# First feed-forward block of a two-block transformer: up product by Strassen's scheme, activations kept off chip, down product in two passes over token halves

**Profiler page.** One profiled execution on the slowest core, in us unless ns is written; L12 is line 12 of the kernel. 1 busy time (PEld: TensorE's weight loads), 2 busy tenths in 40 slices (PEclk: granted clock), 3 DMA queues, 4 the chain that ended last, 5 costly groups with the idle time before them and its releaser, 6 DMA issues. The chain is left out here.

```text
span 3216.6 us, 40246 instructions
## 1 busy us (share of the span) xinstructions
PE 2870.1 (89%) x15609; PEld 2465.3 (77%) x15609; DVE 2113.7 (66%) x3148; ACT 1178.8 (37%) x1678; POOL 830.0 (26%) x328
## 2 busy tenths in 40 slices
PE   4989999799999999998669667879998999999996
PEld 3879997697888888877547665779877878877885
DVE  7626774655455454655379886974534677779999
ACT  5424444222222222223256544651422344443331
POOL 1213331213233323342121531212113133322221
PEclk9989998799999999999879778999999999999998
DMA  6733333402111111111222432122111144456442
GB/s 231 262 115 73 73 77 128 159 26 73 40 53 39 53 51 41 51 53 50 63 72 88 134 78 57 45 72 103 40 40 60 55 161 151 159 195 226 150 148 79
DMA packets 133358, 307.53 MB, mean 96 GB/s; under 512 B 55060, under 2 KB 74007, under 8 KB 116935
## 3 DMA queue, kind: packets, MB, share of 16 engines
q1 hardware_dynamic: 128167, 287.82, 26.9%
q10 hardware_dynamic: 4320, 14.29, 1.3%
q0 software_dynamic: 704, 3.15, 0.3%
HBM read 236.14 MB, written 72.23 MB: 96 GB/s over the span
## 5 line engine op out<-in xcount | busy, mean ns | idle before, releaser
L1083 PE MATMUL psum<-h_hi,w_hl 128*128 128x512 f32 x1600 | 495.1, 391 | 8.6 <-POOL w_hl L1072 5.2
L453 PE MATMUL psum<-w_hl,h_hi 128*128 128x256 f32 (+1 forms) x1920 | 357.1, 289 | 28.7 <-POOL w_hl L416 14.5
L1083 PEld LDWEIGHTS psum<-h_hi,w_hl 128*128 128x128 f32 x1600 | 300.5, 188 | 73.2 <-POOL w_hl L1072 6.0
L453 PEld LDWEIGHTS psum<-w_hl,h_hi 128*128 128x128 f32 x1920 | 308.2, 198 | 30.5 <-issue 15.4
L416 POOL TENSOR_TENSOR w_hl<-w_raw,w_hl 128x2048 fp32r<-128x2048 f32 (+2 forms) x40 | 185.2, 4631 | 563.9 <-ACT w_hl L408 563.9
L1083 PE MATMUL psum<-h_lo,w_hl 128*128 128x512 f32 x800 | 312.0, 390 | 0.0
L1423 DVE TENSOR_TENSOR residual<-residual,psum 128x512 f32<-128x512 f32 x176 | 120.2, 687 | 275.1 <-PE psum L1100 275.0
L1072 POOL TENSOR_TENSOR w_hl<-w_raw,w_hl 128x2048 fp32r<-128x2048 f32 x36 | 181.0, 5028 | 441.6 <-ACT w_hl L1066 441.6
L453 PE MATMUL psum<-h_hi,w_hl 128*128 128x512 f32 (+1 forms) x864 | 256.3, 381 | 38.1 <-POOL h_lo L3357 18.7
L453 PE MATMUL psum<-w_hl,h_lo 128*128 128x256 f32 (+1 forms) x960 | 275.9, 287 | 0.0
L453 PEld LDWEIGHTS psum<-h_hi,w_hl 128*128 128x128 f32 x864 | 161.8, 194 | 69.1 <-POOL h_lo L3357 19.1
(11 more groups left out here) (447 smaller groups left out, 6603.6 us busy)
## 6 DMA issues: line engine op xcount, KB each, us to landing
w_raw<-in_w_up SPq DMA_DIRECT2D x38, 1024.0 KB, 5.0
ffn_a_raw<-ffn_operands SPq DMA_DIRECT2D x56, 512.0 KB, 3.8
ffn_operands<-ffn_ro SPq DMA_DIRECT2D x16, 1024.0 KB, 4.7
ffn_w_down<-in_w_down SPq DMA_DIRECT2D x16, 1024.0 KB, 5.9
ada_w<-in_w_ada ACTq DMA_DIRECT2D x26, 512.0 KB, 4.7
w_raw<-in_w_in_T SPq DMA_DIRECT2D x12, 1024.0 KB, 6.6
ffn_operands<-ffn_ro SPq DMA_DIRECT2D x16, 768.0 KB, 3.2
ada_w<-in_w_ada SPq DMA_DIRECT2D x22, 512.0 KB, 5.2
```

The lines of the kernel that those rows point to most:

```text
L453: mm = pe.matmul(out, lhs, rhs, start=t == 0 and p == 0, stop=t == KT - 1 and p == 2)
L1083: m = pe.matmul(k.bank[first_bank + b][:, :], w[:, t * CW + f * P:t * CW + (f + 1) * P], h[:, t, half * 512:half * 512 + 512], start=t == ...
```

**Timings so far.**

| | before |
|---|---|
| median of 3 runs | 3214.78 us (3214.15 to 3217.57) |
| profiled execution | 3218.41 us, span 3216.6 us |
| TensorE matmul busy | 2870.1 us (89%) |
| VectorE busy | 2113.7 us (66%) |
| ScalarE busy | 1178.8 us (37%) |
| GpSimd busy | 830.0 us (26%) |
| granted TensorE clock, mean | 0.942 of full speed |
| DMA | 307.53 MB, mean 96 GB/s |
| one load of 1,024 KB of up weights | 5.0 us from issue to landing (median) |

**Task.**

```python
D_MODEL, SEQ, D_FF, CONV_WIDTH = 1024, 1024, 2816, 3
...
def causal_depthwise_conv(u, w, b):
    S = u.shape[1]
    up = jnp.pad(u, ((0, 0), (CONV_WIDTH - 1, 0), (0, 0)))
    out = b
    for j in range(CONV_WIDTH):
        out = out + w[j] * up[:, j:j + S]
    return out
...
        h2 = modulate(rms_norm(x, g_norm2[l]), shift2, scale2)
        u = causal_depthwise_conv(h2 @ w_up[l], w_conv[l], b_conv[l])
        val, gte = jnp.split(u, 2, axis=-1)
        x = x + (1 + gate2[:, None, :]) * ((val * jax.nn.silu(gte)) @ w_down[l])
    return rms_norm(x, g_final)
...
    x = layer_norm(x, ln_emb_g, ln_emb_b)   # the second block begins with this
```

**Modification.** In the first feed-forward block, the first 3 of the 22 chunks keep the plain up product. The other 19 use Strassen's scheme (seven products of quarters in place of eight): each of the seven is 4 x 3 matmuls of 512 columns, and the four quarters of a chunk's result (value and gate, left and right tokens) come from seven additions on VectorE. The seven sums of token quarters are made once at the start; the four sums of weight quarters are made for each chunk. VectorE now makes all low parts; the first tap of the convolution moves from VectorE to ScalarE. The activations of each chunk are stored in HBM. The down product no longer alternates with the up product: it follows it, in two passes of 11 pairs of chunks, one for each half of the tokens, and sums all pairs in the eight PSUM banks, so the residual is added once per tile. The residual is stored in HBM at the start and loaded again during the first pass. The loops become unrolled code.

```diff
+UP_ORDER = (1, 6, 5, 7, 2, 3, 4)
...
+    G, PLAIN, H, PAD = NF1, 3, 512, 2
+    J = G // 2
...
+        def up_operand(g, p):
+            s = g % 2
+            return {1: weight(s, 0, 0), 2: weight(s, 1, 0), 3: weight(s, 1, 1), 7: weight(s, 0, 1),
+                    5: blocks(t1[:, :]), 6: blocks(t2[:, :]), 4: blocks(t4[:, :])}[p]
+
...
+                def keep(g):
+                    sp.wait_ge(mult, g + 1)
+                    sp.dma_start(a_kept[g, :, :], a[g % 2][:, :]).then_inc(stored[g % 2], 16)
+
+                def load_w(n):
+                    sp.dma_start(w_raw[n % 3][:, :, :].rearrange("p f n -> p (f n)"), w_down[n % J, :, :])\
+                      .then_inc(w_in[n % 3], 16)
+
+                def load_a(n):
+                    pair, half = n % J, n // J
+                    for s in range(2):
+                        sp.wait_ge(stored[s], 16 * (pair + 1))
+                    sp.dma_start(a_raw[n % 3][:, :, :], a_kept[2 * pair:2 * pair + 2, :, half * H:half * H + H]
+                                 .rearrange("f p n -> p f n")).then_inc(a_in[n % 3], 16)
...
-                def body(j):
-                    wt.load(sp, 0, 2 * j + 1, w_up[2 * j + 2, :, :])
-                    wt.load(sp, 1, j + 1, w_down[j, :, :])
-                    wt.load(sp, 0, 2 * j + 2, w_up[2 * j + 3, :, :])
...
+                for m in range(4):
+                    sp.dma_start(x_kept[:, 2 * m * D:2 * (m + 1) * D], k.x[:, 2 * m:2 * m + 2, :]
+                                 .rearrange("p a n -> p (a n)")).then_inc(x_saved, 16)
...
+                for g in range(PLAIN, G):
+                    sp.wait_ge(low_done, 7 * (g - PLAIN) + 7)
+                    if g + 2 < G:
+                        load_raw(g + 2)
+                    else:
+                        load_w(g + 2 - G)
+                    keep(g - 1)
+                sp.wait_ge(prod, nth(G - 1, 5) + 1)
+                for n in range(3):
+                    load_a(n)
+                sp.wait_ge(prod, all_up)
+                load_w(2)
+                keep(G - 1)
+                for n in range(3, V):
+                    sp.wait_ge(w_lo, n - 2)
+                    load_w(n)
+                    sp.wait_ge(a_lo, n - 2)
+                    load_a(n)
+                    if n < 7:
+                        m = n - 3
+                        sp.dma_start(k.x[:, 2 * m:2 * m + 2, :].rearrange("p a n -> p (a n)"),
+                                     x_kept[:, 2 * m * D:2 * (m + 1) * D]).then_inc(x_back[m], 16)
...
-                def body(j):
-                    g = j + 2
-                    up(2 * g)
-                    down(g - 1, range(8))
-                    up(2 * g + 1)
-                    down(g - 1, range(8, 16))
...
+                    o_hi, o_lo = (blocks(slot(n)[:, i, :]) for i in range(2))
+                    h_hi, h_lo = A[p]
+                    for t in range(4):
+                        for m, (w, h) in enumerate(((o_hi, h_hi), (o_lo, h_hi), (o_hi, h_lo))):
+                            mm = pe.matmul(k.bank[bank][:, :], w[:, t, :], h[:, t, :],
+                                           start=t == 0 and m == 0, stop=t == 3 and m == 2)
+                    mm.then_inc(prod, 1)
...
+                def down(n, tile):
+                    pair = n % J
+                    for half in range(2):
+                        for f in range(2):
+                            for m, (i, j) in enumerate(((0, 0), (1, 0), (0, 1))):
+                                mm = pe.matmul(k.bank[2 * tile + half][:, :], a_set[n % 3][:, j, f, tile * P:(tile + 1) * P],
+                                               w_set[n % 3][:, i, f, half * H:half * H + H],
+                                               start=pair == 0 and f == 0 and m == 0, stop=pair == J - 1 and f == 1 and m == 2)
...
+                for half in range(2):
+                    for pair in range(J - 2):
+                        n = half * J + pair
+                        operands_ready(n)
+                        for tile in range(4):
+                            if n == 0 and tile == 2:
+                                pe.wait_ge(dve_out, all_up)
+                            if half and pair == 0:
+                                pe.wait_ge(dn_out, added(tile))
+                            down(n, tile)
+                    n = half * J + J - 2
+                    operands_ready(n)
+                    operands_ready(n + 1)
+                    for tile in range(4):
+                        down(n, tile)
+                        down(n + 1, tile)
...
+                    for i in range(2):
+                        act.activation(u[:, i, :], raw[:, i, PAD:PAD + S], ACT.Identity, scale=cw[:, g, i, 2:3],
+                                       bias=cw[:, g, i, 3:4]).then_inc(tapped, 1)
...
+                def w_upper(n):
+                    act.wait_ge(w_gated, 2 * n + 2)
+                    if n < 2:
+                        act.wait_ge(prod, nth(G - 1, 7) + 1)
+                    elif n == 2:
+                        act.wait_ge(prod, all_up)
+                    else:
+                        act.wait_ge(pair_mm if (n - 3) % J < J - 1 else bank_mm, n - 2 - (n - 3) // J if (n - 3) % J < J - 1 else 8)
+                    act.activation(w_set[n % 3][:, 0, :, :], w_raw[n % 3][:, :, :], ACT.Copy).then_inc(w_hi, 1)
+
+                def a_upper(n):
+                    act.wait_ge(a_in[n % 3], 16 * (n // 3 + 1))
+                    act.activation(a_set[n % 3][:, 0, :, :], a_raw[n % 3][:, :, :], ACT.Copy).then_inc(a_hi, 1)
...
-                def group(j):
-                    g = j + 1
-                    wt.split_lo(pool, 0, 2 * g)
-                    wt.split_lo(pool, 0, 2 * g + 1)
-                    wt.split_lo(pool, 1, g + 1)
-                    a_part(2 * g, 0)
-                    a_part(2 * g + 1, 1)
...
+                        dve.tensor_tensor(blocks(t1[:, :]), weight(s, 0, 1), weight(s, 0, 0), ALU.subtract).then_inc(t_done, 1)
+                        dve.wait_ge(t_done, at + 1)
+                        dve.tensor_tensor(weight(s, 0, 1), weight(s, 1, 1), weight(s, 0, 1), ALU.subtract)\
+                           .then_inc(t_done, 1)
+                        dve.tensor_tensor(blocks(t2[:, :]), weight(s, 1, 1), blocks(t1[:, :]), ALU.subtract)\
+                           .then_inc(t_done, 1)
...
+                def lower(g, p):
+                    if g < G:
+                        n = nth(g, p)
+                        dve.wait_ge(op_hi, n + 1)
+                        dve.tensor_tensor(blocks(slot(n)[:, 1, :]), up_operand(g, p),
+                                          blocks(slot(n)[:, 0, :]).bitcast(F), ALU.subtract).then_inc(low_done, 1)
...
+                    dve.tensor_tensor(to, k.bank[bank + b][:, :], add[:, :], ALU.add).then_inc(dve_out, 1)
...
+                            dve.scalar_tensor_tensor(out=u[:, i, :], in0=raw[:, i, j:j + S], scalar=cw[:, g, i, j:j + 1],
+                                                     in1=u[:, i, :], op0=ALU.mult, op1=ALU.add)\
+                               .then_inc(partly if j else conved, 1)
...
+                def gate_w(n):
+                    if n < V:
+                        dve.wait_ge(w_in[n % 3], 16 * (n // 3 + 1))
+                        for f in range(2):
+                            dve.tensor_tensor(w_raw[n % 3][:, f, :], w_raw[n % 3][:, f, :], grow[:, :], ALU.mult)\
+                               .then_inc(w_gated, 1)
+
+                def w_lower(n):
+                    dve.wait_ge(w_hi, n + 1)
+                    dve.tensor_tensor(w_set[n % 3][:, 1, :, :], w_raw[n % 3][:, :, :],
+                                      w_set[n % 3][:, 0, :, :].bitcast(F), ALU.subtract).then_inc(w_lo, 1)
...
+                for g in range(PLAIN, G):
+                    if g > PLAIN:
+                        corner(g - 1, C21)
+                    lower(g + 1, 1)
+                    w_sums(g + 1)
+                    if g == G - 1:
+                        dve.wait_ge(gate_in, 16)
+                        gate_w(0)
+                    conv_steps(g - 1)
+                    lower(g + 1, 6)
+                    corner(g, U2)
+                    lower(g + 1, 5)
+                    corner(g, V5)
+                    times_silu(g - 1)
+                    lower(g + 1, 7)
+                    corner(g, W)
+                    corner(g, C22)
+                    lower(g + 1, 2)
+                    corner(g, C11)
+                    lower(g + 1, 3)
+                    if g == G - 1:
+                        gate_w(1)
+                        w_lower(0)
+                        a_lower(0)
+                    corner(g, C12)
+                    lower(g + 1, 4)
+                corner(G - 1, C21)
+                gate_w(2)
+                w_lower(1)
+                a_lower(1)
+                conv_steps(G - 1)
+                times_silu(G - 1)
+                for n in range(2, V):
+                    gate_w(n + 1)
```

(283 more changed lines are left out.)

310 lines of the change are left out of this document (131 added, 179 removed).

**Forecast.** The prediction took TensorE as the bound and summed -51.6 (matmuls) + 2 (start) + 19 (handover) + 3 (half change, reload) - 13 (end) to about -41 us: 3,175 us, range 3,152 to 3,205.

**After the run.** Faster: a run takes 1.5% less time than it did.

The kernel with the change takes 3166.17 us (median of 4 runs, 3160.98 to 3173.4) against 3216.18 us; the ratio is 0.9845 (95% interval 0.9824 to 0.9867), 50 us less. The profiled execution has a span of 3163.5 us, 53.1 us less.

A forecast was written before the change was run, and what follows sets the result against it.

The forecast's parts named there:

- The other terms: Around the removed matmuls in the first feed-forward block: +2 us start, +19 and +3 us between and within products, -13 us end.
- the handover: From up to down product: 19 us back for two late pairs and lower clock, 3 us for half change and residual reloading.
- the end: End of the first feed-forward block: four of eight tiles normalized under the second pass, 13 us gained.
- That step: VectorE per Strassen chunk: 16.9 us of work, about 17.5 with waits, against 19.0 us of matmuls; TensorE stays the bound.
- The strongest doubt: Taps stay near 2.1 us without GpSimd, VectorE needs 21 us per chunk, 38 us lost; doubled handover: 3,231 us; slower 0.06.
- The second pair (pair 1): Down product: needs the weights of pair 2 loaded and gated and two low parts made, about 3 us late.
- The third pair (pair 2): Down product: waits for weights requested only after the last activation, about 10 us late.
- The start: Start of the changed first feed-forward block: 2 us allowed as a loss.
- The main term: Up product: 19 of 22 chunks need 84 matmuls in place of 96, 228 fewer, 51.6 us at 0.226 us each.

**Why the prediction was right, and where its terms were off.**

The main cause of the measured gain is the count of matmuls on the engine that sets the time. From the first Strassen chunk to the last down matmul (785 to 1408 us) TensorE was busy 611 of 623 us at a granted clock of 0.99, nearly all of it at the higher of the two levels, 2.4 GHz, and Strassen's scheme takes away 228 of its matmuls: 228 x 0.2267 us = 51.7 us of a gain of 53 us in the span. With those 228 matmuls issued again and all else left as changed, the kernel took 0.9991 of the time before, and each chunk 21.93 us in place of 19.21. The other terms nearly cancel: 18.9 us lost in the up product and at the handover, 20.0 us gained at the end.

**TensorE stays the bound, VectorE just holds.** The prediction summed VectorE's work to about 17.5 us per chunk from the distances of its instructions (0.60 us per pass over 512 columns, 4.87 us for four taps), against 19.0 us of matmuls. Measured: 259.49 of 288 us busy, 17.3 us of each 19.21. That step held, and also with the first tap put back on VectorE (97% busy) the chunk period did not change.

**The taps without GpSimd.** The strongest doubt was that the taps would keep their mean of 2.1 us when GpSimd is idle. It did not come true. The taps before the change (700 to 1400 us), then the two costliest groups of VectorE after it, in the Strassen stretch (busy us, mean ns, idle before):

```profile
L1410 DVE SCALAR_TENSOR_TENSOR ffn_u<-ffn_raw,ffn_conv,ffn_u 128x1024 f32<-128x1024 f32 x84 | 171.9, 2108 | 0.0
```

```profile
L1600 DVE SCALAR_TENSOR_TENSOR ffn_u<-ffn_raw,ffn_conv,ffn_u 128x1024 f32<-128x1024 f32 x61 | 74.3, 1279 | 0.0
L1573 DVE TENSOR_TENSOR ffn_ring<-w_raw,ffn_ring 128x512 fp32r<-128x512 f32 x60 | 41.2, 686 | 0.0
```

The taps' mean is 1279 ns, 2108 ns before the change.

**The handover was put too dear.** For the step from the up to the down product the prediction took 19 us for two late pairs of chunks and a lower clock, and 3 us for the change of halves and the reloading of the residual; measured are 10.0 us for all of it. The second pair (pair 1), put at 3 us late, was not late at all: VectorE gates the weights of the pair after it ahead of its low parts; they were requested at 1158.51, gated from 1163.28, and the low parts stood at 1169.0, while TensorE was on the first pair until 1170.3. The third pair (pair 2) was late by 6.71 us, not 10. The reason given, weights that are requested only behind the last activation, was right: they are those of pair 3, which VectorE gates ahead of the low parts of pair 2. VectorE waited for them until 1182.33, and with that one load requested earlier it gated at once, TensorE's wait fell to 0.44 us, and the down product took 8.3 us less. So the wait and the clock after it make up most of the handover. In the 4 us after the wait the granted clock was 0.50, the lower of the two levels, 1.2 GHz:

```profile
1188.00:1192.00 4.00, 3.82 (x9) 3.11 (x10) 3.29 (x4) 0.86 (x1) 0.00 (x0) 0.50 1.03 424
```

**The end was put too cheap.** The prediction counted 13 us of gain over the whole end and named one reason, that four of the eight token tiles are normalized under the second pass; measured are 20.0. After the last down matmul 9.1 us are gained. With the normalization of the first half held back behind the last addition, TensorE waited 16.03 us there and the kernel took about 14 us more: the overlap with the second pass is what shortens this part. The other 10.9 us are waits and lower clock inside the last pairs before, with a wait of 6.49 us for an addition to the residual as the largest. The new down product adds the residual once per tile and has no such wait; this is read from the two traces, no run tried it alone.

**The start and the pace.** The prediction allowed 2 us for the start; it costs 5.6: VectorE comes late to the first Strassen chunk, and TensorE waits 4.31 us, with a lower clock behind it. And each Strassen chunk takes 0.17 us more than 84 matmuls at the old pace, 3.3 us in all, which had no term in the sum.

The two large errors, 12 us at the handover and 7 us at the end, both made the kernel faster than forecast; start and pace take back 7 of these 19. That leaves 12 us in the block, and the median came out 9 us under the forecast of 3,175 us, inside a range 53 us wide. The main term held (51.6 us forecast, 51.7 at the measured pace); that the errors of the others partly cancelled is luck.

**What to carry to other kernels.**

Where one engine is busy throughout, count its instructions and read its pace from something that repeats (here 32.64 us per 144 matmuls); for the engine that takes over work, add up what it does per period, from distances between starts with its neighbours idle. A tenth to spare was enough here, and with 3% to spare the period was still the same. What moved the time besides lay at the seams: operands of the next phase that were requested behind the last result of the one before cost 8.3 us, and a reduction split into halves let the first half's follow-up run under the second.

**What the runs showed of the hardware that was not expected.**

**A VectorE pass waits out a GpSimd pass whole.** At the start of the block after the change, the timelines of VectorE and of GpSimd show:

```profile
733.69 2.29 DVE L1670 TENSOR_TENSOR ffn_sum<-ffn_sum,h_lo 128x2048 f32<-128x2048 f32 x1
736.01 6.58 DVE L1671 TENSOR_TENSOR ffn_sum<-ffn_sum,h_lo 128x2048 f32<-128x2048 f32 x1
742.51 2.28 DVE L1672 TENSOR_TENSOR ffn_sum<-h_hi 128x2048 f32<-128x2048 f32 x1
```

```profile
735.23 5.21 POOL L1072 TENSOR_TENSOR w_hl<-w_raw,w_hl 128x2048 fp32r<-128x2048 f32 x1 [3.79 <-ACT w_hl L1066]
```

GpSimd's pass ends at 740.44 us, and VectorE's ends 2.15 us later, about the 2.29 us that such a pass takes alone, as if it had done nothing while GpSimd's ran. A second pass, at 751.68 us, takes 6.58 us as well. The Trainium skill states the same in "SBUF — State Buffer", section "SBUF: two separate sides": VectorE with two inputs in SBUF, the on-chip memory, and a GpSimd operation that reads SBUF share one port pair as an exclusive lock, and "the other fully blocks". The trace agrees, with 6.58 us in place of 2.29. The two passes lose 8.6 us, and VectorE had no wait of more than 0.4 us from 731.4 us until the last chunk ahead of the Strassen ones was nearly done (785 us). So they are a likely source of its late arrival there, for which TensorE waits 4.31 us; no run took GpSimd's two passes away.

**Products on the token sums run a little slower.** In the Strassen stretch the 12 matmuls of a product on a sum of token quarters take 2.77 to 2.79 us from start to start, those on a plain quarter 2.72 us:

```profile
1133.58 2.95 PE L1293 MATMUL psum<-ffn_s,ffn_ring 128*128 128x512 f32 x12
1136.37 0.63 PE L1293 MATMUL psum<-h_hi,ffn_ring 128*128 128x512 f32 x2
...
1141.82 5.69 PE L1293 MATMUL psum<-ffn_s,ffn_ring 128*128 128x512 f32 x24
1147.35 0.62 PE L1293 MATMUL psum<-h_hi,ffn_ring 128*128 128x512 f32 x2
```

From 1136.37 to 1141.82 there are two plain products, 5.45 us, and from 1141.82 to 1147.35 two on sums, 5.53 us. Three of seven products are on sums, which makes about 0.16 us per chunk, close to the 0.17 us of the pace. Why they are slower stays open; it was not tried.
